# A decoder layer: one float32r product of 256 columns per weight unit done as two of 128

**Trace summary.** How to read it: one execution, slowest core, us unless ns; L and a number is a source line. 1 busy time by engine, 2 the same in 40 slices (tenths; PEclk the granted TensorE clock), 3 DMA queues, 4 the chain that set the end, 5 groups by cost and what they waited for, 6 DMA issues and landing times.

```text
span 622.8 us, 15455 instructions
## 1 busy us (share of the span) xinstructions
PE 613.2 (98%) x6716; PEld 598.1 (96%) x6716; DVE 420.0 (67%) x491; ACT 296.7 (48%) x345; POOL 91.8 (15%) x92
## 2 busy tenths in 40 slices
PE   8999999999999999999999999999999999999996
PEld 8999999999999999999988899999999999999996
DVE  5866887765556369968994337978666666665663
ACT  6644555443334274434665544544544444443332
POOL 0017700000114000020005524004100000000130
PEclk9999999999999999999999999999999999999999
DMA  9677666556555245685232232356566655656551
GB/s 300 210 243 220 196 202 202 194 174 192 166 177 190 94 136 193 189 187 161 86 126 82 71 95 81 105 190 193 159 202 202 201 183 187 188 169 207 179 170 67
DMA packets 100672, 105.40 MB, mean 169 GB/s; under 512 B 2244, under 2 KB 98732, under 8 KB 100628
## 3 DMA queue, kind: packets, MB, share of 16 engines
q1 hardware_dynamic: 99380, 101.47, 51.2%
q0 software_dynamic: 1088, 3.02, 2.2%
q10 hardware_dynamic: 160, 0.27, 0.1%
HBM read 103.50 MB, written 1.25 MB: 168 GB/s over the span
## 4 chain that ended last, share of the span: by engine, by line
PE 87%; DVE 6%; DMA 3%; ACT 3%; issue 0%; SPq 0%; ACTq 0%; DVEq 0%
PE two L1464 25%; PE two L1465 24%; PE two L1466 24%; PE two L1460 12%; DVE w_lo L906 3%; ACT w_hi L532 2%; DMA w_raw<-in_ffn_down 1%; DMA w_raw<-in_ffn_up 1%; DMA w_raw<-in_ffn_gate 1%; DVE w_lo L916 1%; PE two L1738 1%; PE two L1739 1%; PE two L1740 1%; PE two L1883 0%; DVE hlo_f L925 0%
## 5 line engine op out<-in xcount | busy, mean ns | idle before, releaser
L532 ACT ACTIVATE w_hi<-w_raw 128x2048 fp32r<-128x2048 f32 (+1 forms) x86 | 162.5, 1889 | 244.2 <-PE two L1466 207.9
L906 DVE TENSOR_TENSOR w_lo<-w_raw,w_hi 128x2048 fp32r<-128x2048 f32 (+1 forms) x86 | 199.7, 2322 | 87.7 <-ACT w_hi L532 87.3
L1464 PE MATMUL two<-hlo_f,w_hi 128*128 128x256 f32 x640 | 177.4, 277 | 1.0 <-DVE silu L958 0.8
L1465 PE MATMUL two<-hhi_f,w_lo 128*128 128x256 f32 x640 | 176.9, 276 | 0.0
L1466 PE MATMUL two<-hhi_f,w_hi 128*128 128x256 f32 x640 | 176.9, 276 | 0.0
L1464 PEld LDWEIGHTS two<-hlo_f,w_hi 128*128 128x128 f32 x640 | 120.3, 188 | 2.2 <-DVE w_lo L906 1.2
L1465 PEld LDWEIGHTS two<-hhi_f,w_lo 128*128 128x128 f32 x640 | 120.2, 188 | 0.0
L1466 PEld LDWEIGHTS two<-hhi_f,w_hi 128*128 128x128 f32 x640 | 120.1, 188 | 0.0
L1464 PE MATMUL two<-hid_lo_t,w_hi 128*128 128x256 f32 x352 | 98.4, 280 | 0.5 <-DVE w_lo L906 0.3
L1465 PE MATMUL two<-hid_hi_t,w_lo 128*128 128x256 f32 x352 | 97.9, 278 | 0.0
L1466 PE MATMUL two<-hid_hi_t,w_hi 128*128 128x256 f32 x352 | 97.9, 278 | 0.0
(11 more groups left out here) (342 smaller groups left out, 983.5 us busy)
## 6 DMA issues: line engine op xcount, KB each, us to landing
w_raw<-in_ffn_up SPq DMA_DIRECT2D x21, 1024.0 KB, 5.3
w_raw<-in_ffn_gate SPq DMA_DIRECT2D x20, 1024.0 KB, 5.4
w_raw<-in_w_in SPq DMA_DIRECT2D x20, 1024.0 KB, 5.1
w_raw<-in_ffn_down SPq DMA_DIRECT2D x16, 896.0 KB, 4.6
w_raw<-in_ffn_down SPq DMA_DIRECT2D x8, 1024.0 KB, 4.9
w_raw<-in_w_out SPq DMA_DIRECT2D x4, 1024.0 KB, 5.0
w_raw<-in_proj_a SPq DMA_DIRECT2D x4, 512.0 KB, 3.7
w_raw<-in_proj_b SPq DMA_DIRECT2D x4, 512.0 KB, 4.2
```

Of the source, the lines that this page charges most:

```text
L532: nc.scalar.activation(whi[slot][:, 0:kts], raw[slot][:, 0:kts], ACT.Copy).then_inc(sg["hi_ready"], 1)
L906: nc.vector.tensor_tensor(wlo[slot][:, 0:kts], raw[slot][:, 0:kts], whi[slot][:, 0:kts].bitcast(F32), ALU.subtract).then_inc(sg["lo_ready" ...
L1464: mm(dst, whi[slot][:, k_, cols], xl, start=start, stop=False)
L1465: mm(dst, wlo[slot][:, k_, cols], xh, start=False, stop=False)
```

**Starting point.**

- median of 3 runs: 624.23 us
- the profiled execution, its own time: 624.64 us
- its span in the profile: 622.8 us
- TensorE products, busy: 613.2 us, 98%, 6716
- TensorE weight loads, busy: 598.1 us, 96%, 6716
- VectorE, ScalarE, GpSimd busy: 67%, 48%, 15%
- granted TensorE clock, mean: 1.0 of full speed
- DMA: 105.40 MB, mean 169 GB/s

**Reference program.**

```python
def swiglu(h, w_gate, w_up, w_down):
    return (jax.nn.silu(h @ w_gate) * (h @ w_up)) @ w_down
...
        x = x + 0.5 * swiglu(rms_norm(x, norm_ffn1[l]), ffn1_gate[l], ffn1_up[l], ffn1_down[l])
        h = rms_norm(x, norm_mix[l])
        proj = h @ w_in[l]
...
        merged = jax.nn.sigmoid(ga) * (y_a @ proj_a[l]) + jax.nn.sigmoid(gb) * (y_b @ proj_b[l])
        x = x + merged @ w_out[l]
        x = x + 0.5 * swiglu(rms_norm(x, norm_ffn2[l]), ffn2_gate[l], ffn2_up[l], ffn2_down[l])
    return rms_norm(x, norm_final)
```

**Change tried.** In `three`, where the k tile is the third and the output columns are the unit's first 128, the product of `whi` with the low part is issued twice, for tokens 0 to 127 and 128 to 255, with the same weights, each into its half of the PSUM region. All other products keep their operands; they are issued through `part`, which sets the stop flag on each.

```diff
             def three(dst, slot, k_, cols, xh, xl, start, stop):
 
-                mm(dst, whi[slot][:, k_, cols], xl, start=start, stop=False)
-                mm(dst, wlo[slot][:, k_, cols], xh, start=False, stop=False)
-                return mm(dst, whi[slot][:, k_, cols], xh, start=False, stop=stop)
+                if k_ == 2 and cols.start == 0:
+                    for ts in (slice(0, P), slice(P, T)):
+                        part(dst[:, ts], whi[slot][:, k_, cols], xl[:, ts], start)
+                else:
+                    part(dst, whi[slot][:, k_, cols], xl, start)
+                part(dst, wlo[slot][:, k_, cols], xh)
+                return part(dst, whi[slot][:, k_, cols], xh)
```

**Forecast.** The prediction took TensorE's product stream, busy 613.2 of 622.8 us, to set the end; 89 splits at 0.11 us added 9.8 us, less perhaps a few tenths hidden in waits, for a forecast of 633.9 us, range 632.0 to 654.5 us.

**Outcome.** Slower: a run takes 1.4% more time than it did.

The changed kernel took 632.56 us (median of 6 executions, 631.3 to 633.23), the kernel before 623.94 us beside it (6 executions). The ratio is 1.0139, 95% interval [1.0122, 1.0155], so about 8.7 us slower. With 19 further executions of the kernel before and 10 of the changed one the ratio was 1.0086 [1.0052, 1.012]; the experiments show why the two differ. The ratios leave out executions more than 1.5% above the fastest of the same kernel; here these are the upper end of one spread at full clock, so lowest, highest and mean are given too.

The account below looks back on a forecast made before the run.

Parts of the forecast that it names:

- The count of 89 places: Splits in TensorE's stream: 40 and 18 in units, 24 in down projections, 3 in w_out, 4 in proj_a.
- A product of 128 columns can't go faster than its load, so each half costs what the whole did: At each split on TensorE, the load of 128 columns alone needs about 0.11 us, so each half takes that.
- The price of a place: Each split on TensorE adds one product with its weight load, about 0.11 us; 89 of them make 9.8 us.
- the reading of one stretch as the pitch of the whole stream: TensorE's dense stream: 27 products of 256 columns from 57.93 to 60.99 us, 0.113 us each, taken for pricing the splits.
- the forecast of +9.8 us: Added TensorE time over the whole kernel: 89 splits x 0.11 us, giving 633.9 us.
- waits for `w_lo` hide a few tenths: PE's few waits for `w_lo` may hide a few tenths of a us of the added time.
- The dearer rival: At the splits, products below 256 columns run as plain f32: 0.45 us per pair, 29.8 us more, 654 us; chance one in three.
- The rival in which the second half's load hides because its weights are the same: At the splits, the load hides in the queue ahead, both halves take their 256 columns' time: 624.4 us; within 0.2% 0.04.
- VectorE, ScalarE and DMA stayed out of it: DVE, ACT and the DMA were said to have room and get a little more.

**Why the prediction was right on the time, with two errors that partly cancel.**

The main cause of the longer time is the extra weight loads: each of the 89 places sends one more pair of load and product down a stream that already moves at the pitch of its loads, and adds 0.127 us, 11.3 us in all if the stream otherwise runs at its short pitch. Doing each place in four pieces of 64 columns, with two more loads, took 653.9 us, 21.4 more than two pieces and 0.12 us per added load.

- The count of 89 places was right: 6805 products after, 6716 before.
- "A product of 128 columns can't go faster than its load, so each half costs what the whole did" was right in kind. The Trainium skill, "TensorE: Matmul & The Clock Gate", section "LDWEIGHTS (loading the stationary operand)", gives the load as its columns over 1.2, so 107 ns for 128; the trace agrees roughly, with loads 0.108 to 0.12 us apart. That page's section on the back-to-back issue gap has 134 cycles for an isolated product of 128 columns, an estimated 0.056 us. The trace agrees where it can be seen: in 88 of the 89 places the second half started 0.057 to 0.061 us after the first. So a half is quick by itself, and the time goes into the loads: the product behind the second half starts 0.11 us after it and the next another 0.17, while the loads keep their 0.11 to 0.12.
- The price of a place was mis-sized: 0.11 us in the sum, 0.127 measured (units of 5.567 us with a split, 5.44 without). The sum had the extra load, 0.11 us, and left out that the next few products come 0.114 to 0.119 us apart in place of 0.113. With that term put right alone, the forecast would have been 624.2 + 11.3 = 635.5 us.
- The step that failed is the reading of one stretch as the pitch of the whole stream. Between 57.93 and 60.99 us the kernel before moved at 0.1133 us per product, but 1150 to 1370 of its products of 256 columns, a quarter or more of the 4652, ran at 0.1178, at the same full clock. The stream falls into the long pitch at some waits or other disturbances and keeps it, for up to about 150 us in one trace. Behind a split it was always short: 83 places in the trace of the changed kernel have a dozen products behind them without a wait, and all ran at 0.113 to 0.114 us per product. Most of them had been short ahead of the split too, but seven places in three traces came at the end of 45 to 76 products at the long pitch, and the stream was short behind all seven. A split so costs 0.127 us in a unit at the short pitch and saves 5.654 - 5.567 = 0.09 us in one at the long pitch. This gave back 3.5 to 4.3 us in the profiled pair. That the forecast of +9.8 us came near the measured 8.7 is in part luck: the price per place was too low, and what the splits give back was left out. The forecast also let waits for `w_lo` hide a few tenths; in the profiled pair TensorE's idle time fell by 1.4 us.
- The dearer rival, that below 256 columns float32r loses its rate and runs as plain float32 does (654 us), is refuted by the halves' own timeline: both together take 0.17 us where it had 0.45. A milder form, in which 128 columns cost what 256 do and 64 cost half, falls too: four pieces of 64 took 653.9 us where it had 632.6, and the second half starts 0.06 us after the first where it had 0.107. Nothing measured before the change spoke against this rival.
- The rival in which the second half's load hides because its weights are the same (624.4 us) is refuted: loads and products rise together by 89, and the loads stay evenly spaced through the split.
- Right as well: VectorE, ScalarE and DMA stayed out of it.

The size of the effect depends on what the kernel before happened to do. In its first 6 executions all but one took about 624 us, mostly at the short pitch, and the ratio was 1.0139; over 19 later ones, from 622.0 to 634.2 us, it was 1.0086. The changed kernel moved only from 630.7 to 633.2 in 16 timed executions, since each unit sets the pitch right; what is left at the long pitch, about 400 products, is mostly in the mixing part. With the stop flags changed and no split, 10 executions spread from 624.1 to 633.5 us, like the kernel before, and in the trace of one of 631.6 us span runs of some 900 and 1260 products stayed at the long pitch through about 45 units. So the split, and not the flags, sets the pitch. With the split in every second unit the kernel took 626.6 us (625.0 to 628.2), 5.2 us below the full change and level with the kernel before: half the extra loads saved, and the short pitch mostly kept. That the split causes the return is shown by these seven places, the 45 units without it, and the spreads. Why a disturbed stream comes back at one pitch or the other, and what in the split resets it (the extra load or the shorter product), was not tried; the cause of the two pitches stays open.

**What to carry to other kernels.**

In a stream where each product has its own 128 x 128 weights, count pairs of load and product, not columns: here a float32r product of 128 or 64 columns, with its load, was no cheaper than one of 256, and cutting one in two cost a whole further one. Judge such a stream by products started in a window, not by busy share, and read the pitch in several stages before it goes into a sum. If a kernel's executions spread by 1 to 2% at the full clock, look for two pitches, and compare spreads as well as medians.

**What the runs showed of the hardware.**

A stream of the same products and loads runs at 0.1133 or 0.1178 us per product of 256 columns, within one execution too, at a granted clock of 1.00 and with the engine 100% busy in both. The longest run at the long pitch had about 1260 products, 450 to 598 us in the trace without the split. In the seven places where a pair of half products met a steady long pitch, the short one followed. The two pitches spread the whole kernel's time over 12 us (622.0 to 634.2 in 19 executions). Busy shares don't show them; the number of products started in a window does, 841 against 808 in 95 us.

A float32r product of 128 columns lets the next one start after 0.057 to 0.061 us and one of 64 columns after 0.028 to 0.032 us, but with a 128 x 128 load for each product this lasts for one product only: the loads stay 0.11 to 0.12 us apart, and the products fall back to that.
